# A stage boundary without its barrier: HGRN to attention in a two-layer hybrid backbone, with three loads moved ahead of it

### What is the reference?

```python
def adaln(cond, w_mod, b_mod):
    m = (jax.nn.silu(cond) @ w_mod + b_mod)[:, None, :]
    return jnp.split(m, 3, axis=-1)

def even_mixer(h, w_in, w_out, lb, out_gain, rel_bias, s0, ctx_kv):
    parts = jnp.split(h @ w_in, np.cumsum(EVEN_SPLITS)[:-1].tolist(), axis=-1)
    q_a, z_f, z_b, v_a, g_a, q_b, k_b, v_b, g_b = parts
    o_a, s_fin = hgrn2_bidirectional(q_a, z_f, z_b, v_a, lb, s0)
    ...
        o_b = neighbourhood_attention(qh, kh, vh, ctx_kv[0], ctx_kv[1], rel_bias)
    y = jnp.concatenate([o_a * jax.nn.silu(g_a), merge_heads(o_b) * jax.nn.silu(g_b)], axis=-1)
    return y @ w_out, s_fin, kh, vh

def neighbourhood_attention(q, k, v, k_ctx, v_ctx, rel_bias):
    ...
        bias = bias_tab[:, dr_idx[None, None, :, None], dc_idx]
        s_loc = jnp.einsum('bhjqd,bhkjnd->bhjqkn', qb, k_blk).astype(jnp.float32) * scale + bias
```

### What does the change do?

HGRN joins the stages that end with no barrier. In its place the engines wait for HGRN's own events. In the last head of HGRN, SyncE loads the first bias table and GpSimd the first modulation chunk and the weights of the second pair of heads ("at", 1). So that the first chunk has a place that is free by then, the three chunk buffers change their order. Behind HGRN's last events GpSimd loads chunk 1 ahead of the second pair's cached keys and values, chunk 2 behind them; SyncE stores the values first and loads the gate rows and the second table after. In the diff the parts follow one another as: the plan and buffers, TensorE (`hgrn_left`), ScalarE, GpSimd in attention, GpSimd at the end of HGRN, SyncE at the end of HGRN, SyncE in attention.

```diff
-    OPEN = {plan.index(("attn",)), plan.index(("out", 0)), plan.index(("rg",))}
+    OPEN = {plan.index(("hgrn",)), plan.index(("attn",)), plan.index(("out", 0)), plan.index(("rg",))}
...
-            L.wm = [v.rearrange("p (k n) -> p k n", k=8) for v in (yT_all[:, 6, 0:2048], yT_all[:, 7, 0:2048], atb(6400, 2048))]
+            L.wm = [v.rearrange("p (k n) -> p k n", k=8) for v in (atb(6400, 2048), yT_all[:, 6, 0:2048], yT_all[:, 7, 0:2048])]
...
+            def hgrn_left():
+                for n in range(len(hg_turns) - len(HG_BANKS), len(hg_turns)):
+                    q.wait_ge(*hg_taken(n))
+                q.wait_ge(*sg["hg_kd"].at(39))
+                for m in (38, 39):
+                    q.wait_ge(*sg["hg_N"].at((m, "all")))
+                q.wait_ge(*sg["hg_attb"].at(len(hg_pairs) - 1))
+                q.wait_ge(*sg["hg_og"].at(hg_last_sum))
...
+            hgrn_left()
...
+            for d in range(2):
+                for seg in range(2):
+                    q.wait_ge(*sg[f"o_sh{d}{seg}"].at(3))
...
+            q.wait_ge(*sg["hg_og"].at(hg_last_sum))
             pool.memset(L.Vc[0], 1.0).then_inc(*sg["at_ones"].up(0))
             pool.memset(L.Vc[1], 1.0).then_inc(*sg["at_ones"].up(1))
             cached(0)
...
+            q.wait_ge(*sg["hg_o"].at(hg_last_o))
             pool.memset(L.Vb[:, 4:8], 1.0).then_inc(*sg["at_ones"].up("V1"))
+            modulation(1)
+            q.wait_ge(*sg["hg_dec"].at((0, 3, 0, 0)))
             cached(1)
-            modulation(0, 1, 2)
-            load_w(worder["at", 1])
+            modulation(2)
             modulation(3)
             weights(0)
...
+            for d in range(2):
+                q.wait_ge(*sg["hg_scan"].at(((0, 3, 0), d)))
+            load_mod(A, 0)
+            q.wait_ge(*hg_last_use(3))
+            load_w(worder["at", 1])
...
+            q.wait_ge(*sg["hg_taken_dve"].at(hg_last_q))
+            for d in range(2):
+                q.wait_ge(*sg["hg_kq"].at(((0, 3, 0), d)))
+                q.wait_ge(*sg["hg_AB"].at(((0, 3, 0), d)))
+            load_table(lays[p + 1], 0)
...
-            gate_row(0)
-            gate_row(1)
-            table(0)
...
+            values(0)
+            q.wait_ge(*sg["hg_y"].at(hg_last_sum))
+            gate_row(0)
+            gate_row(1)
+            q.wait_ge(*sg["hg_o"].at(hg_last_o))
             table(1)
-            values(0)
```

More of the change, by code:

```diff
@@ L379, in build_once @@
     HG_BANKS = [0, 1, 7]
+    hg_last_sum = hg_sums[-1]
+    hg_last_o = (*hg_pairs[-1],)
     hg_last_q = [x for x in hg_turns if x[0] == "Q"][-1]
@@ L1951, in pre, with load_mod @@
             load_w(1)
+        def load_mod(L, i):
+            pool.dma_start(out=L.wm[i % 3], in_=w_mod[AT_MOD[i][0]].rearrange("(k p) n -> p k n", p=128)[:, :, AT_MOD[i][1]:AT_MOD[i][1] + 256]).then_inc(*sg[f"wmod{i % 3}"].up(i, 16))
         def nothing(p, *a):
@@ L1975, in modulation @@
                         q.wait_ge(*sg["at_x"].at(("M", i - 3)))
-                    pool.dma_start(out=L.wm[i % 3], in_=w_mod[AT_MOD[i][0]].rearrange("(k p) n -> p k n", p=128)[:, :, AT_MOD[i][1]:AT_MOD[i][1] + 256]).then_inc(*sg[f"wmod{i % 3}"].up(i, 16))
+                    load_mod(L, i)
             def weights(hp):
@@ L2089, in hgrn, with load_table @@
                     q.wait_ge(*sg[f"o_sh{d}{seg}"].at(3))
+        def load_table(L, hp):
+            sp.dma_start(out=L.bias[hp % 2], in_=pm[:, hp * 2560:(hp + 1) * 2560].rearrange("p (h q) -> p h q", h=2)).then_inc(*sg[f"bias{hp % 2}"].up(hp, 16))
         def attn(p, L):
@@ L2094, in table @@
                     q.wait_ge(*sg["at_add"].at((at_step(hp - 2, "R", 7), 1)))
-                sp.dma_start(out=L.bias[hp % 2], in_=pm[:, hp * 2560:(hp + 1) * 2560].rearrange("p (h q) -> p h q", h=2)).then_inc(*sg[f"bias{hp % 2}"].up(hp, 16))
+                load_table(L, hp)
             def gate_row(g):
```

### Where does the old version spend its time?

The page is one execution under the profiler, slowest core; times in us unless marked ns, Lnnn a source line. Parts: engine busy times, 40 slices in busy tenths (PEclk is TensorE's granted clock), DMA queues, the critical chain, the costliest instruction groups (busy, mean ns, idle before and its releaser), DMA issues.

```text
span 1239.9 us, 20069 instructions; the slowest of 8 cores (1209.5 to 1239.9 us)
## 1 busy us (share of the span) xinstructions
PE 960.5 (77%) x6661; PEld 464.2 (37%) x6661; DVE 862.3 (70%) x1363; ACT 830.4 (67%) x1104; POOL 93.4 (8%) x111
## 2 busy tenths in 40 slices
PE   0349988786787976888888869977687888877696
PEld 0334434343343533444444434532233333332243
DVE  2444758887788643445363567665899999987997
ACT  4568759897696852554746644556798988899043
POOL 0100010101002041012000100010000000000000
PEclk9999988898897997999998979998799999999798
DMA  9970030404004049859220887752210220023958
GB/s 286 237 171 2 13 35 6 43 2 48 1 1 46 1 102 124 106 99 104 57 44 1 169 192 285 237 130 21 22 18 5 22 22 5 1 35 48 351 195 305
DMA packets 113284, 111.28 MB, mean 90 GB/s; under 512 B 69216, under 2 KB 90912, under 8 KB 112672
## 3 DMA queue, kind: packets, MB, share of 16 engines
q0 software_dynamic: 79392, 28.84, 21.7%
q1 hardware_dynamic: 33792, 81.16, 20.2%
HBM read 114.68 MB, written 24.15 MB: 112 GB/s over the span
## 4 chain that ended last, share of the span: by engine, by line
PE 44%; ACT 15%; DVE 14%; DMA 12%; issue 11%; POOL 2%; SPq 1%; DVEq 0%; ACTq 0%; POOLq 0%
PE psum L648 12%; PE psum L949 9%; PE psum L840 8%; DVE phase L1388 6%; DMA persist<-w_in_e 5%; DVE phase L1380 4%; DMA phase<-w_mod 3%; PE psum L989 3%; DMA phase<-xall 2%; ACT phase L1346 2%; PE psum L998 2%; PE psum L700 1%; ACT phase L1342 1%; PE psum L911 1%; DMA persist<-w_out_o 1%
## 5 line engine op out<-in xcount | busy, mean ns | idle before, releaser
L648 PE MATMUL psum<-persist 128*128 128x512 bf16 x1280 | 318.9, 400 | 78.7 <-ACT phase L1329 25.7
L648 PEld LDWEIGHTS psum<-persist 128*128 128x128 bf16 x1280 | 124.9, 101 | 250.8 <-issue 130.4
L1380 DVE TENSOR_TENSOR phase<-psum,phase 128x512 f32<-128x512 f32 (+4 forms) x200 | 135.4, 696 | 119.3 <-ACT phase L1256 58.1
L840 PE MATMUL psum<-persist 128*128 128x512 bf16 x608 | 150.8, 397 | 15.6 <-ACT phase L1205 5.7
L949 PE MATMUL psum<-phase,persist 128*128 128x512 bf16 x640 | 145.2, 386 | 2.4 <-DVE phase L1380 2.3
L1388 DVE SCALAR_TENSOR_TENSOR phase<-psum,persist,phase 128x256 bf16<-128x256 f32 (+5 forms) x151 | 122.5, 846 | 14.8 <-PE psum L648 7.2
L1045 ACT ACTIVATE phase<-phase 128x1024 bf16<-128x1024 f32 x60 | 63.2, 1054 | 86.3 <-DVE phase L1380 77.1
L1238 ACT ACTIVATE phase<-phase 128x768 bf16<-128x768 f32 (+1 forms) x64 | 50.2, 789 | 100.7 <-DVE phase L1380 96.7
L1388 DVE SCALAR_TENSOR_TENSOR phase<-phase 128x512 bf16<-128x512 f32 (+3 forms) x84 | 97.2, 1184 | 28.1 <-ACT phase L1321 17.5
L1380 DVE TENSOR_TENSOR phase<-phase 128x256 bf16<-128x256 bf16 (+10 forms) x162 | 95.5, 620 | 20.4 <-ACT phase L1346 16.1
L949 PEld LDWEIGHTS psum<-phase,persist 128*128 128x128 bf16 x640 | 62.5, 99 | 76.8 <-issue 8.7
(11 more groups left out here) (153 smaller groups left out, 1425.7 us busy)
## 6 DMA issues: line engine op xcount, KB each, us to landing
phase<-xall SPq DMA_DIRECT2D x20, 1024.0 KB, 13.0
xres<-phase SPq DMA_DIRECT2D x10, 1024.0 KB, 8.4
phase<-xres SPq DMA_DIRECT2D x10, 1024.0 KB, 13.5
y_all<-phase SPq DMA_DIRECT2D x10, 1024.0 KB, 8.8
phase<-w_mod SPq DMA_DIRECT2D x8, 1024.0 KB, 16.8
persist<-w_in_e POOLq DMA_DIRECT2D x32, 256.0 KB, 10.7
persist<-w_mod POOLq DMA_DIRECT2D x11, 512.0 KB, 13.4
phase<-pm SPq DMA_DIRECT2D x4, 1280.0 KB, 7.7
```

What stands on the lines that cost most here:

```text
L648: ins = pe.matmul(out, lhsT=w[:, k, c0:c0 + n], rhs=rhs_of(k), start=k == 0, stop=k == 7)
L840: ins = pe.matmul(bk, lhsT=w[:, k, c0:c0 + 128], rhs=hT_all[:, k, t0:t0 + 512], start=k == 0, stop=k == 7)
L1380: return dve.tensor_tensor(out=out, in0=in0, in1=in1, op=op)
```

### What were the times without the change?

| | |
|---|---|
| time, median of 3 runs | 1242.62 us (1239.59 to 1248.71) |
| the profiled execution | 1241.52 us, span of its slowest core (core 6) 1239.9 us |
| spans of the other cores | 1209.5 to 1235.9 us |
| TensorE busy | 960.5 us, 77% |
| VectorE busy | 862.3 us, 70% |
| ScalarE busy | 830.4 us, 67% |
| GpSimd busy | 93.4 us, 8% |
| DMA | 111.28 MB, mean 90 GB/s |

### What was expected?

TensorE, idle on two loads at attention's start, was taken to bound the kernel. Waits of 13.15 and 3.84 us, barrier 0.3 and clock 2.4 made 19.7 us, less 3 for a new wait: 1226 us, range 1219 to 1234.

### What happened to the run time?

Faster: a run takes 1.0% less time than it did.

The changed kernel took 1234.16 us (median of 6 runs, 1225.18 to 1290.4), the kernel before 1246.86 us beside it. The ratio is 0.9899 (95% interval 0.9851 to 0.9948): about 1% faster, some 12.6 us (6.5 to 18.6). One of the six runs, 1290.4 us, had one die at a granted clock of 0.84; such runs are in the medians and ranges given here, but are left out of every ratio and of every mean over runs.

What follows compares the result with a forecast made beforehand.

Steps and rivals of the forecast that it cites:

- the price of the second pair's weights: Start of attention: TensorE's 3.84 us wait for these weights ends through early loading, with slow-clock time given back besides.
- The first chunk: Start of attention: TensorE's 13.15 us wait for the first modulation chunk goes, as it is loaded in HGRN's last head.
- slow clock: Matmuls right behind each wait ran slow (granted clock 0.51 between 462 and 475); about 2.4 us would be given back.
- The barrier: Between HGRN and attention: of TensorE's 1.10 us idle most stays, because of VectorE's last take; 0.3 us counted as gain.
- The new wait: Attention's first steps, chunks 3 to 5 and third pair's weights on busy DMA queues: 3 us taken off the gain.
- 13.38 us wait for a later chunk: Inside attention: a 13.38 us wait that hangs on an event there and was forecast to stay.
- The forecast's 19.7 us: Start of attention: waits of 13.15 and 3.84 us, 0.3 for the barrier and about 2.4 of clock, together 19.7 us.
- The forecast's own way to the other side: Attention's later chunks arrive late by the first's saving; gain 4 us or less, 1244 us; within 1% given 0.24.

### Why was the prediction right in direction and too large?

The forecast was 1226 us (1219 to 1234) from 1242.62, a gain of 16.6 us; measured were 1234.16, a gain of about 12.6 us, just outside that range. The main cause of the gain is the first modulation chunk, loaded in HGRN's last head: TensorE no longer waits for it, and its matmul comes 9.8 us sooner after attention's first score. The step that failed is the price of the second pair's weights: 5.3 us were added for them, and the stretches show less than 1 us.

**The first chunk: right, but priced on its worst core.** The forecast gave 13.15 us of waiting and 0.8 us of slow clock, read on the slowest core. Over the eight cores the wait was 7.2 to 13.2 us, 9.8 in the mean. From attention's first score to the chunk's matmul the eight cores took 18.9 us in the mean before and 9.1 after, the slowest core 22.3 before. The chunk's own eight matmuls went from 1.86 to 1.03 us as forecast, but the stretch from them to chunk 1 stayed (11.2 us before, 11.0 after). With all three loads put back into attention, and still no barrier, the wait returned at 3.2 to 9.6 us and the kernel took 1246.24 us (ratio 0.9966, interval 0.9928 to 1.0005); with the whole change 0.9899. With only the chunk early the ratio was 0.9945 (0.9908 to 0.9982). The weights behind it were then waited for up to 10.0 us, and the sum from the first score to chunk 3 was 42.5 us against 39.2; with the table late or the weights late it was 38.2 and 39.8. So a second early load takes away a second wait up to chunk 3. Over attention as a whole (here from its first score to the score that opens the fourth pair of heads) it is not shown to matter: the kernel with only the chunk early took 212.3 us and the whole change 213.6, against 221.3 before, and the mean spans of all cores over their runs were 1222.6 and 1222.5 us, against 1231.4 before.

**The barrier: right.** It was priced at 0.3 us. With the early loads kept and the barrier put back the ratio was 0.9898, the same as without it. Only with the loads late does its absence show, as they then start sooner: the first stretch was 15.9 us instead of 18.9.

**The second pair's weights: the step that failed.** The forecast added 3.84 us of waiting and 1.5 us of slow clock, as if each idle gap of TensorE came off the end. In the means the stretch from chunk 1 to chunk 2 fell by 3.8 us (8.3 to 4.5), and the next grew by 3.4 (11.2 to 14.6). With the weights alone put back late, the two stretches took 19.9 us together against 19.1, and the kernel was no slower (0.9874, interval 0.9809 to 0.9938). The wait lay over another one. Here is VectorE with its neighbours in the timeline of the changed kernel, core 5:

```profile
477.93 0.63 ACT L1268 ACTIVATE phase<-phase 128x512 f32<-128x512 f32 x1
...
478.73 1.41 DVE L1395 TENSOR_TENSOR phase<-psum,phase 64x512 f32<-64x512 f32 x2 [2.81 <-ACT phase L1268]
...
480.31 0.69 DVE L1395 TENSOR_TENSOR persist<-phase 128x512 bf16<-128x512 f32 x1 [0.17 <-DVE phase L1395]
481.04 0.69 DVE L1399 TENSOR_SCALAR phase<-psum 128x512 bf16<-128x512 f32 x1
...
481.88 3.57 PE L842 MATMUL psum<-persist 128*128 128x512 bf16 x8 [2.90 <-DVE phase L1399]
```

And the same work in the kernel before, core 6:

```profile
482.71 1.03 PE L818 MATMUL psum<-persist,phase 128*2 128x256 bf16 x8
...
487.64 0.63 ACT L1256 ACTIVATE phase<-phase 128x512 f32<-128x512 f32 x1
488.44 1.41 DVE L1380 TENSOR_TENSOR phase<-psum,phase 64x512 f32<-64x512 f32 x2 [2.80 <-ACT phase L1256]
...
489.37 3.44 PE L840 MATMUL psum<-persist 128*128 128x512 bf16 x8 [3.84 <-DMA persist<-w_in_e]
```

VectorE, in its fixed order, first finishes the softmax of a block, which waits for ScalarE's reciprocal (L1268), and only then takes the projection out of its bank (L1399). TensorE has two banks for such projections, needs this one back, and stops for 2.90 us; it stopped for the same 2.90 us on the four cores where the weights, issued late again, were there in time. The block's softmax starts 5.73 us behind chunk 1's matmul in both kernels (478.73 and 473.00 with the change, 488.44 and 482.71 before). So the old wait for weights, which ended at 489.37, ran while this work was due anyway.

Nor was the slow clock given back on this core: from chunk 2 to chunk 3 its granted clock was 0.79, and the eight matmuls behind the wait took 3.57 us. Over the eight cores they took 1.89 to 3.57 us with the change, and those behind the wait for the weights 1.89 to 3.44 us before. The Trainium skill, "TensorE: Matmul & The Clock Gate", section "Wait — 56ns, not 53.3ns?", has a 512-column matmul start every 426.7 ns cold (1.2 GHz) and every 215.7 ns warm (2.4 GHz). The trace agrees roughly: 3.57 and 1.89 us for eight are 446 and 236 ns each.

**The new wait: right in size, by luck, and wrong in place.** Three us were taken off for one short new wait at chunks 3 to 5. None came there. It came at chunk 12, whose stretch grew from 7.2 to 9.5 us in the means, with waits of 0.8 to 5.1 us on seven of eight cores (before, 0.8 to 2.6 on five). The forecast also said that a 13.38 us wait for a later chunk would stay. That was a misreading: 13.38 us was the load's own time in the chain of waits, from issue to landing, and TensorE idled for 1.33 us of it, as its own row in the kernel before says (core 6):

```profile
576.30 1.03 PE L818 MATMUL psum<-persist,phase 128*2 128x256 bf16 x8 [1.33 <-DMA persist<-w_mod]
```

In the run after, the same load took 16.42 us. With chunk 12 issued ahead of the weights that held it back, the stretch was 6.2 us on all cores, attention 4.6 us shorter than with the change alone, and the kernel took 1230.68 us (0.987).

**The sum.** The forecast's 19.7 us to the third chunk were 10.4 us in the means (49.6 to 39.2) and 11.2 on the slowest core of each run (53.7 to 42.5). Over attention it was 7.7 us in the means (221.3 to 213.6). The times gave 12.6 us with an interval of 6.5 to 18.6, and the mean span of all cores fell by 8.9 us over the runs (1231.4 to 1222.5); what lies between 7.7 and 12.6 is not resolved. The forecast's own way to the other side, all later chunks late by what the first one saved, did not occur, as only one did, by 2.3 us.

**What stays open.** Why the wait at chunk 12 grew is not settled: its issue hangs on the same events as before and only its buffer is another, and in the runs with the weights late, with the table late or with the chunk alone the stretch was 7.0, 7.3 and 6.2 us. Both kernels with all three loads early and the old order at chunk 12 (barrier or not) had it long, 9.5 and 8.8. The HGRN stage ahead of the change also differed: 302.4 us in the mean before, 310.1 after, with waits for the fourth head's weights of 2.5 to 6.5 us against 7.2 to 9.7. The kernel with chunk 12 first has the same program up to there, and took 303.9 us, with cores from 296.2 to 313.8. The spans over many runs also speak against a lasting loss of 7.7 us there, as it would have used up nearly all of the 8.9 us. So such a difference comes and goes between runs and was not put down to the change; what sets it was not tried.

### What carries over to other kernels?

A gap with "waited for DMA" is worth its length only if the next wait in the order is not due at the same moment: look at what the other engines were doing when the gap ended, and price the gap by the distance between two later landmarks. Moving only the load that is waited for first can move the wait to the next: here up to 10.0 us at the weights, until a second load had left as well. And a gap read on the slowest core is the worst of eight: 13.15 us there was 9.8 us in the mean. Last, in a chain of waits a DMA's time is the load's, not the idle time of the engine behind it: take that from the engine's own row.

### What did the runs show of the hardware that was not expected?

The same load of head weights (four issues of 256 KB by GpSimd) kept TensorE waiting for 2.5 us on one core and 6.5 on another of the same run, and for 7.2 to 9.7 us on all eight cores of another run, at a place that the change does not touch. The slowest of the four issues took 7.0 to 11.0 us to land over the cores of the first run and 11.6 to 14.1 over those of the second. Loads of this form are thus not to be taken as a fixed time: in the kernel before, the chunk's wait alone ranged from 7.2 to 13.2 us over the cores of one run. The cores' spans spread by 20 us in the changed kernel's profiled run and by 30 us in that of the kernel before. What sets these differences is not shown.
